# Adding the two halves of a split attention output by a matmul with a folded identity, in an encoder layer

**Profile.** The page is one execution under the profiler, slowest core; times in us unless marked ns, Lnnn a source line. Parts: engine busy times, 40 slices in busy tenths (PEclk is TensorE's granted clock), DMA queues, the critical chain, the costliest instruction groups (busy, mean ns, idle before and its releaser), DMA issues. The chain is left out here.

```text
span 1618.5 us, 30220 instructions
## 1 busy us (share of the span) xinstructions
PE 1449.3 (90%) x8946; PEld 1261.0 (78%) x8947; DVE 1125.9 (70%) x2208; ACT 927.7 (57%) x1625; POOL 483.4 (30%) x345
## 2 busy tenths in 40 slices
PE   5999989999976899999999999973999999999940
PEld 5999977777754899999999999972777788777820
DVE  8787548999955888888888888877444333444237
ACT  3444338787855766666666666632555544556325
POOL 1212124575520011111121111122454534544218
PEclk9999999999988999999999999995899999999975
DMA  8865542534444112211112221126798787796576
GB/s 286 303 226 200 211 145 86 189 144 173 165 147 138 61 39 93 72 65 59 59 60 80 76 78 59 47 97 198 233 270 263 182 248 207 200 273 164 104 224 257
DMA packets 126214, 250.09 MB, mean 155 GB/s; under 512 B 24498, under 2 KB 77746, under 8 KB 126132
## 3 DMA queue, kind: packets, MB, share of 16 engines
q1 hardware_dynamic: 94000, 160.97, 28.7%
q0 software_dynamic: 12528, 45.99, 12.3%
q10 hardware_dynamic: 19604, 42.09, 6.8%
HBM read 154.35 MB, written 94.67 MB: 154 GB/s over the span
## 5 line engine op out<-in xcount | busy, mean ns | idle before, releaser
L1736 DVE TENSOR_TENSOR d_probs_t_lo<-d_pt_ps,d_probs_t_hi 128x512 fp32r<-128x512 f32 x256 | 164.9, 686 | 63.4 <-ACT d_probs_t_hi L1650 61.8
L1914 POOL TENSOR_TENSOR d_h_tile<-d_s_tile,d_ln_g_b 128x512 f32<-128x512 f32 x30 | 38.9, 1296 | 532.3 <-ACT d_s_tile L1683 514.6
L1650 ACT ACTIVATE d_probs_t_hi<-d_pt_ps 128x512 fp32r<-128x512 f32 x256 | 139.2, 596 | 95.9 <-PE d_pt_ps L1531 89.5
L1712 DVE TENSOR_REDUCE d_neg_max<-d_s_ps 128x1 f32<-128x1024 f32 x128 | 155.6, 1215 | 3.5 <-PE d_s_ps L1520 3.5
L121 PE MATMUL acc<-k_hi,wl_hi 128*128 128x256 f32 x512 | 145.2, 284 | 4.5 <-DVE k_lo L576 4.5
L121 PE MATMUL e_a_ps<-up_hi,e_xt_hi 128*128 x336 | 136.6, 406 | 10.8 <-issue 5.5
L1633 ACT ACTIVATE d_probs<-d_s_ps,d_neg_max 128x1024 f32<-128x1024 f32 x128 | 143.5, 1121 | 4.2 <-DVE d_neg_max L1712 4.2
L122 PE MATMUL acc<-k_lo,wl_hi 128*128 128x256 f32 x512 | 144.3, 282 | 0.0
L123 PE MATMUL acc<-k_hi,wl_lo 128*128 128x256 f32 x512 | 144.3, 282 | 0.0
L1531 PE MATMUL d_pt_ps<-ident,d_probs 128*128 128x128 f32 x1024 | 132.9, 273 | 4.7 <-ACT d_probs L1633 3.2
L1545 PE MATMUL d_ot_ps<-d_probs_t_hi,d_v_split 128*128 128x256 f32 x512 | 127.4, 287 | 8.3 <-DVE d_probs_t_lo L1736 8.3
(11 more groups left out here) (405 smaller groups left out, 4079.2 us busy)
## 6 DMA issues: line engine op xcount, KB each, us to landing
up_raw<-in_exp_w SPq DMA_DIRECT2D x32, 1024.0 KB, 13.0
down_raw<-in_exp_w SPq DMA_DIRECT2D x16, 1024.0 KB, 13.0
d_h_tile<-h_dram SPq DMA_DIRECT2D x16, 522.0 KB, 4.7
h_dram<-v_all ACTq DMA_DIRECT2D x16, 512.0 KB
ht_hi_dram<-k_hi ACTq DMA_DIRECT2D x8, 1024.0 KB, 4.3
ht_lo_dram<-k_lo ACTq DMA_DIRECT2D x8, 1024.0 KB, 6.7
q_dram<-wq_raw ACTq DMA_DIRECT2D x16, 512.0 KB, 3.0
d_q_tile<-q_dram SPq DMA_DIRECT2D x16, 512.0 KB, 4.2
```

What stands on the lines that cost most here:

```text
L1650: act.activation(pt_hi[:, c * HALF:(c + 1) * HALF, h % 2], pt_ps[c][:], ACT.Copy).then_inc(pth_done[c], 1)
L1712: dve.tensor_reduce(nm[:, u, h:h + 1], s_ps[h % 2][:], AX, ALU.max, negate=True).then_inc(nm_done, 1)
L1736: dve.tensor_tensor(pt_lo[:, part, h % 2], pt_ps[c][:], pt_hi[:, part, h % 2].bitcast(F32), ALU.subtract)\
L1914: pool.tensor_tensor(h1[:, part], s_t[u][:, part], g_b[:, part], ALU.mult).then_inc(hg_done, 1)
```

**Timings so far.**

- time, median of 3 runs: 1620.63 us (1620.24 to 1620.84)
- time of the profiled execution: 1620.24 us
- its span in the profile: 1618.5 us
- TensorE matmul, busy: 1449.3 us (90%)
- TensorE weight load, busy (beside the matmuls): 1261.0 us (78%)
- VectorE, busy: 1125.9 us (70%)
- ScalarE, busy: 927.7 us (57%)
- GpSimd, busy: 483.4 us (30%)

**Computes.**

```python
def bidir_block_attention(q, k, v):              # per sequence of 1024, 8 query heads of 64, 2 key/value heads
    ...
    def one_block(q_blk):
        s = jnp.einsum('bkgqd,bksd->bkgqs', q_blk, kt, preferred_element_type=jnp.float32) * scale
        p = jax.nn.softmax(s, axis=-1)
        return jnp.einsum('bkgqs,bksd->bkgqd', p.astype(vt.dtype), vt)
...
def mixer(h, w_in, ...):
    proj = h @ w_in
    ...
    attn = bidir_block_attention(q, k, v)
    ...
    lru = (h_fwd + h_bwd) * jax.nn.gelu(y_lru.astype(jnp.float32))
    merged = jnp.concatenate([rms_norm(attn, attn_out_g, LN_EPS),
                              rms_norm(lru, lru_out_g, LN_EPS)], axis=-1).astype(h.dtype)
    return merged @ w_out
...
def trunk(x, ...):                               # for x_prompt and x_sample, (1, 1024, 1024) each
    h = layer_norm(x, ln_in_g, ln_in_b)
    for l in range(DEPTH):                       # DEPTH = 1
        mix = mixer(h, ...)
        h = layer_norm(DEEPNORM_ALPHA * h + mix, ln1_g[l], ln1_b[l])
        ffn = hier_moe(h, ...)                   # 16 experts, 2 for each token
        h = layer_norm(DEEPNORM_ALPHA * h + ffn, ln2_g[l], ln2_b[l])
    return h
```

**Change tried.**

`turn_back` transposed both 128-column halves of `ot` (one for each head), VectorE added the two groups of 64 columns that came out of each (`tensor_reduce` into `o_sum`), and the division by the row sum was done by ScalarE for three pairs and by VectorE for the last one. Now `turn_back` multiplies each half of `ot`, as the weight, by `fold`, a 128x64 tile that holds two 64x64 identities one above the other: transposition and sum in one float32 matmul with 64 columns. So two pairs fit where one did, and VectorE divides four heads at once, straight from PSUM, twice for each tile. `o_sum`, ScalarE's division and two semaphores go. Three pieces of VectorE's rest of a tile move to other heads: `norm_end` from head 3 to 2, `route_rows` from head 5 to 3, the second `half_stats` from head 7 to 6.

```diff
--- before.py
+++ after.py
@@ -1334,6 +1334,7 @@
         r_rows = sb("router_rows", [P, 2, RW])
         r_off = sb("router_offset", [P, RW])
         ones = sb("ones", [P, P])
+        fold = sb("fold", [P, HD])
         vs = sb("v_split", [P, NT, NKV, 2, HD], F32R)
         q_t = [sb(f"q_tile{u}", [P, NQ, P], F32R) for u in range(2)]
         pr = [sb(f"probs{j}", [P, SEQ]) for j in range(2)]
@@ -1343,7 +1344,6 @@
         nm = sb("neg_max", [P, 2, NQ])
         rsum = sb("rsum", [P, 2, NQ])
         rinv = sb("rinv", [P, NQ])
-        o_sum = sb("o_sum", [P, PAIRS, 2, HD])
         o_n = sb("o_n", [P, QW])
         junk = sb("junk", [P, QW])
         yt = sb("lru_tile", [P, FT, P])
@@ -1393,8 +1393,6 @@
         ots_done = sem("o_t_read")
         back_done = sem("o_turned_back")
         back_free = sem("o_turned_back_read")
-        on_act = sem("o_normed_by_act")
-        on_dve = sem("o_normed_by_dve")
         rinv_done = sem("rinv_done")
         ssa_done = sem("ssa_done")
         m_done = sem("m_bank_written")
@@ -1507,7 +1505,7 @@
 
         @block.tensor
         def _(pe):
-            pe.wait_ge(ones_made, 2)
+            pe.wait_ge(ones_made, 3)
 
             def scores(t, u, h):
                 if h == 0:
@@ -1538,6 +1536,10 @@
                     if not post and h == 1:
                         pe.wait_ge(vl_made, 1)
                     need(pe, ots_done, PAIRS * t + h // 2)
+                    if h == 1:
+                        need(pe, back_free, 2 * t)
+                    if h == 5:
+                        pe.wait_ge(back_free, 2 * t + 1)
                     for k in range(TPS):
                         if k % HALF == 0:
                             pe.wait_ge(ptl_done[k // HALF], n + 1)
@@ -1549,9 +1551,9 @@
 
             def turn_back(t, i):
                 pe.wait_ge(ots_done, PAIRS * t + i + 1)
-                need(pe, back_free, PAIRS * t + i)
                 for e in range(2):
-                    last = pe.transpose(ot_ps[:, BACK + e * P:BACK + (e + 1) * P], ot[:, e * P:(e + 1) * P], ident[:])
+                    at = BACK + (2 * (i % 2) + e) * HD
+                    last = pe.matmul(ot_ps[:, at:at + HD], ot[:, e * P:(e + 1) * P], fold[:], start=True, stop=True)
                 last.then_inc(back_done, 1)
 
             def project_to(out, first_k, cut):
@@ -1597,8 +1599,7 @@
                     pe.wait_ge(yl_done, t)
                     project(FT, 0)
                 if h == 1:
-                    pe.wait_ge(on_act, (PAIRS - 1) * t)
-                    pe.wait_ge(on_dve, t)
+                    pe.wait_ge(back_free, 2 * t)
                     turn_o()
                 if h in (2, 4):
                     project(FT, h // 2)
@@ -1612,8 +1613,7 @@
             project_to(last_out[0], FT, 0).then_inc(lru_proj, 1)
             turn_back(NT - 1, PAIRS - 1)
             project_to(last_out[1], FT, 1).then_inc(lru_proj, 1)
-            pe.wait_ge(on_act, (PAIRS - 1) * NT)
-            pe.wait_ge(on_dve, NT)
+            pe.wait_ge(back_free, 2 * NT)
             turn_o()
             project_to(last_out[2], FT, 2).then_inc(lru_proj, 1)
             pe.wait_ge(m_free, NQ * NT + 1)
@@ -1660,19 +1660,7 @@
                         act.activation(w_hi[:, :, D:], w_rg[:], ACT.Copy).then_inc(rh_made, 1)
                 beside()
 
-            def norm_pair(t, i):
-                act.wait_ge(rinv_done, PAIRS * t + i + 1)
-                act.wait_ge(back_free, PAIRS * t + i + 1)
-                if i == 0:
-                    need(act, m_done, NQ * t + 2)
-                for e in range(2):
-                    head = 2 * i + e
-                    last = act.activation(o_n[:, head * HD:(head + 1) * HD], o_sum[:, i, e], ACT.Copy, scale=rinv[:, head:head + 1])
-                last.then_inc(on_act, 1)
-
             def aux(t, u, h, post, late):
-                if h % 2 and h > 1:
-                    norm_pair(t, h // 2 - 1)
                 if h == 1 and post:
                     act.wait_ge(m_done, NQ * t + 2)
                     act.activation(m_hi[:, 0:FT], m_ps[:].rearrange("p (k t) -> p k t", k=FT), ACT.Copy)\
@@ -1699,7 +1687,8 @@
         def _(dve):
             dve.memset(ones[:], 1.0).then_inc(ones_made, 1)
             dve.memset(var[:], 1.0).then_inc(ones_made, 1)
-            dve.wait_ge(ones_made, 2)
+            dve.tensor_tensor(fold[:], ident[:, 0:HD], ident[:, HD:2 * HD], ALU.add).then_inc(ones_made, 1)
+            dve.wait_ge(ones_made, 3)
             LRU_LINKS = 2 + RSQRT_LINKS_WIDE
             EARLY = LRU_LINKS + 1 + RSQRT_LINKS_WIDE
             LINKS = 5 + RSQRT_LINKS_WIDE
@@ -1751,27 +1740,18 @@
                         dve.tensor_tensor(r_rows[:, 1], m_ps[:, RW:2 * RW], rb_b[:], ALU.add).then_inc(rows_read, 1)
                 beside()
 
-            def add_parts(t, u, i):
-                pair = slice(2 * i, 2 * i + 2)
-                dve.wait_ge(back_done, PAIRS * t + i + 1)
-                if i < PAIRS - 1:
-                    need(dve, on_act, (PAIRS - 1) * (t - 1) + i + 1)
-                dve.nop(nofuse=True)
-                dve.reciprocal(rinv[:, pair], rsum[:, u, pair]).then_inc(rinv_done, 1)
-                dve.tensor_reduce(o_sum[:, i], ot_ps[:, BACK:BACK + 2 * P].rearrange("p (e c d) -> p e d c", e=2, c=2), AX, ALU.add)\
-                   .then_inc(back_free, 1)
-
-            def norm_last_pair(t):
-                i = PAIRS - 1
-                dve.wait_ge(rinv_done, PAIRS * t + i + 1)
-                dve.wait_ge(back_free, PAIRS * t + i + 1)
-                dve.nop(nofuse=True)
-                need(dve, ssa_done, t)
-                dve.nop(nofuse=True)
-                need(dve, m_done, NQ * t + 2)
-                dve.nop(nofuse=True)
-                dve.tensor_tensor(o_n[:, 2 * i * HD:2 * (i + 1) * HD].rearrange("p (e d) -> p e d", e=2), o_sum[:, i],
-                                  rinv[:, 2 * i:2 * i + 2].unsqueeze(2).broadcast_to([P, 2, HD]), ALU.mult).then_inc(on_dve, 1)
+            def norm_o(t, u, half):
+                part = slice(half * GQ, (half + 1) * GQ)
+                dve.wait_ge(p_done, NQ * t + (half + 1) * GQ)
+                dve.reciprocal(rinv[:, part], rsum[:, u, part]).then_inc(rinv_done, 1)
+                dve.wait_ge(rinv_done, 2 * t + half + 1)
+                dve.wait_ge(back_done, PAIRS * t + 2 * half + 2)
+                if half == 0:
+                    need(dve, ssa_done, t)
+                    need(dve, m_done, NQ * t + 2)
+                dve.tensor_tensor(o_n[:, half * 256:(half + 1) * 256].rearrange("p (h d) -> p h d", h=GQ),
+                                  ot_ps[:, BACK:BACK + 256].rearrange("p (h d) -> p h d", h=GQ),
+                                  rinv[:, part].unsqueeze(2).broadcast_to([P, GQ, HD]), ALU.mult).then_inc(back_free, 1)
 
             def half_stats(t, half):
                 dve.nop(nofuse=True)
@@ -1825,10 +1805,9 @@
             def aux(t, u, h, post, late):
                 use = NQ * t + h + 1
                 if h == 0 and post:
-                    add_parts(t - 1, 1 - u, PAIRS - 1)
-                    norm_last_pair(t - 1)
-                if h % 2 == 0 and h:
-                    add_parts(t, u, h // 2 - 1)
+                    norm_o(t - 1, 1 - u, 1)
+                if h == 4:
+                    norm_o(t, u, 0)
                 if h in (0, 2, 4) and post:
                     dve.wait_ge(m_done, use)
                     add_lru(t, u, h // 2, m_ps).then_inc(m_free, 1)
@@ -1839,21 +1818,18 @@
                                           m_hi[:, 0:FT].bitcast(F32), ALU.subtract).then_inc(m_free, 1)
                     if post:
                         norm_start(links_of(t, late, 0), t, post, late)
-                if h == 3 and post:
+                if h == 2 and post:
                     norm_end(links_of(t, late, START if late else 1 + GUESS), t, post, late)
                 if h in (3, 5, 6) and post:
                     cut = (3, 5, 6).index(h)
                     dve.wait_ge(m_done, use)
                     add_attn(u, cut, m_ps).then_inc(m_free, 1)
-                    if cut == 1:
+                    if cut:
                         dve.wait_ge(m_free, use)
-                        half_stats(1 - u, 0)
-                if h == 5 and late:
+                        half_stats(1 - u, cut - 1)
+                if h == 3 and late:
                     dve.wait_ge(ln_done, t - 1)
                     route_rows(links_of(t, late, LINKS - 2), t - 2, u)
-                if h == 7 and post:
-                    dve.wait_ge(m_free, use - 1)
-                    half_stats(1 - u, 1)
                 if h == 7:
                     dve.wait_ge(yh_done, t + 1)
                     dve.tensor_tensor(m_lo[:, FT:KD], yt[:], m_hi[:, FT:KD].bitcast(F32), ALU.subtract).then_inc(yl_done, 1)
@@ -1863,8 +1839,7 @@
             t = NT
             dve.wait_ge(lru_proj, 1)
             add_lru(t, 0, 0, last_out[0]).then_inc(sum_made, 1)
```

(3 more changed lines are left out.)

**Estimate beforehand.** TensorE was taken to set the pace in the attention stage, busy 99.41 of 100 us. 1620.6 + 14.7 (passes) + 2.8 (head 7) = 1638, a little off for overlap: 1637 us, range 1629 to 1642 us.

**After the run.** Change in run time: +1.0%.

The kernel after takes 1640.79 us (median of 4 runs, 1638.03 to 1641.86) against 1620.74 us for the kernel before beside it (1620.24 to 1621.93): a ratio of 1.0104, with a 95% interval from 1.0089 to 1.0119. It is slower by about 20 us, near the forecast of 1637 us and within its range. In 22 further runs on record the kernel after took 1632.88 to 1640.52 us, with a median of 1637.5 us; the kernel before, in the 19 runs that the experiments stand beside, had a median of 1623.27 us. By these the loss is about 14 us, so its size is known only to a few microseconds.

The account below looks back on a forecast made before the run.

Parts of the forecast that it names:

- What TensorE pays for: In turn_back, each pass, not its columns, is paid for: 0.11 us, four passes a pair, 0.44 us against 0.21 us before.
- strongest way to the other side: In turn_back, four short passes pipeline at 0.05 us each, a pair stays 0.21 us, time stays 1620 us; same 0.06.
- What is worth almost nothing: In the attention stage, adds taken off VectorE and six small divisions a tile off ScalarE lie off the path.
- Head 7: Statistics of 0.68 us moved to head 6 overfill VectorE's 0.54 us idle before the low part: 0.2 us, 14 times, +2.8 us.
- The microsecond taken off: From the sum of 1638 a little off, to 1637 us, since a stall and a longer turn_back can overlap.
- the term of 14.7 us: In turn_back, float32 matmuls for transposes cost TensorE 0.23 us more for each of 64 pairs, about +14.7 us.

Follow-up runs that it names:

- the new order alone: Kernel before with only VectorE's three moves made (norm_end to head 2, route_rows to head 3, second half_stats to head 6); old transposes, sums and divisions stay: 1624.63 us, ratio 1.0012.

**Why the prediction was right, and where a size was off.**

**The cause.** The change is slower because a true float32 matmul takes two passes of TensorE where a transpose takes one, in a stage in which TensorE has hardly any time to spare (it was busy for 99.41 of 100 us before). For each pair of heads `turn_back` now makes four passes in place of two, and holds TensorE for 0.45 us in place of 0.22 us; a pass is one record of TensorE in the trace. A tile has four pairs, and in 15 of the 16 tiles nothing makes up for it. With only that changed in the kernel before (float32 matmuls with the full identity for the transposes) the time was 1637.04 us, a ratio of 1.0080 (1.0059 to 1.0101), and a tile took 36.15 us against 35.22 us. With the change whole but its fold in one pass (operands in fp32r) the time was 1623.98 us, a ratio of 1.0004 (0.9990 to 1.0018), and a tile took 35.42 us.

**What TensorE pays for.** The prediction read 0.11 us a pass from a float32 matmul that the kernel already had, at 40 columns, and took it that 64 columns cost as much. That held: 0.45 us for four passes at 64 columns, and the same 0.45 us at 128. Its strongest way to the other side, that short passes would pipeline at half the price, did not come about; halving the columns gave back nothing.

**What is worth almost nothing.** The prediction put the work taken off VectorE and ScalarE off the path. In the steady tiles that held: over eleven tiles VectorE's busy time fell from 329.13 to 318.49 us and ScalarE's from 254.24 to 238.73 us, and TensorE got none of it: with the fold in one pass all this relief was there, and a tile still took 0.20 us more than before. In the first tile, which has no projections to fill TensorE, the relief was worth something: TensorE's three waits there for VectorE's low part fell from 4.4 to 3.8 us in sum, and the tile from 25.3 to 24.6 us.

**Head 7.** This is the last of a tile's eight heads, and TensorE has no projection to do in it. The prediction said that the statistics moved to head 6 would delay VectorE's low part of the probabilities, and with it TensorE, by about 0.2 us, 14 times, 2.8 us in all. The mechanism was right: the wait grew from 0.20 to 0.35 us, and with the statistics put back it was 0.20 us again and a tile took 36.15 us in place of 36.30 us. The term was a little too large: it measured 0.15 us, 2.1 us in 14 tiles.

**The microsecond taken off.** The prediction added 14.7 us for the passes of 64 pairs to the 2.8 us at head 7, and took 1 us off, because the longer `turn_back` and the stall at head 7 might overlap. That step failed: in the steady tiles they do not overlap. The passes alone cost 36.15 - 35.22 = 0.93 us a tile, the new order alone 35.39 - 35.22 = 0.17 us, and the whole change 36.30 - 35.22 = 1.08 us, which is their sum but for 0.02 us. The sum was too large all the same, for a reason that the prediction did not have: it charged all 64 pairs, and three of them stand in the first tile, where TensorE waits for ScalarE's probabilities behind each. With the passes alone that wait fell from 0.75 to 0.52 us and the tile became no longer, so the term of 14.7 us measured 13.9 us in the stage. With the 0.6 us that the first tile gained by the relief of VectorE, the stage grew by 15.6 us and not by 17.5 us. That taking off a microsecond brought the forecast nearer is luck.

**The rest.** The measured loss is 20 us by the four runs taken beside the kernel before, and about 14 us by 22 further runs (median 1637.5 us) against 19 of the kernel before (1623.27 us). The 15.6 us of the stage lie between, and the runs of the kernel after spread from 1632.88 to 1641.86 us, so the runs give no reason to look for a further loss beyond the stage. In the profiled execution 3 us more lie ahead of the stage, where both kernels run the same program: TensorE's mean granted clock between 470 and 500 us was 0.76 there and 0.89 in the kernel before, and in the four kernels of the experiments it was 0.88 to 0.90. That this clock also makes the spread of the timed runs is likely but not shown, since they have no trace.

**What to carry to other kernels.**

Count what a rewrite costs on the engine that is full before counting what it saves on the others: the fold took four sums a tile off VectorE and six small divisions off ScalarE, and paid with 0.23 us a pair on TensorE. A transpose and a matmul with an identity give the same layout but not the same number of passes when the operands are float32, and fewer columns did not make up for it: a pass of 64 columns cost as much as one of 128. When work moves between heads on an engine that is not full, look for the one place in the cycle where the full engine waits for it; here that was the head without a projection. A tile at the edge of a pipeline has other limits than those in the middle, so a cost for each tile is not simply multiplied by the number of tiles.

**What the runs showed of the chip that was not expected.**

A pass with 64 columns and one with 128 held TensorE for the same time, 0.11 us, to the resolution of the trace, in float32 (0.45 us for four, at either width) and in one fp32r pass for each head (0.22 us for two, at 64 columns) alike.

The Trainium skill, in "TensorE: Matmul & The Clock Gate", section "Back-to-back issue gap", says that in a stream of weight loads and matmuls both set the spacing together, so that the gap computed from the columns alone is too small at few columns. The trace agrees: the spacing did not fall when the columns were halved, and each of the 256 passes had a weight load of its own. Passes and weight loads doubled together in every run, so which of the two sets the 0.11 us is not shown.

The granted clock ahead of the stage also differed from one execution to another of the same program there, 0.76 to 0.90 as a mean between 470 and 500 us. In the kernel after (0.76) TensorE ran 0.1 us behind the kernel before (0.89) at 484 us and 3.3 us behind it at 501 us, with the same instructions between.
